# An encoder block on eight cores: gate products of the recurrence from halves, the left branch and the queries ahead of the later gates, and the first pieces of input and weights cut smaller

**Profile.** The page is one execution under the profiler, slowest core; times in us unless marked ns, Lnnn a source line. Parts: engine busy times, 40 slices in busy tenths (PEclk is TensorE's granted clock), DMA queues, the critical chain, the costliest instruction groups (busy, mean ns, idle before and its releaser), DMA issues.

```text
span 201.9 us, 2412 instructions; the slowest of 8 cores (197.7 to 201.9 us)
## 1 busy us (share of the span) xinstructions
PE 190.2 (94%) x928; PEld 100.1 (50%) x928; DVE 77.9 (39%) x154; ACT 77.6 (38%) x134; POOL 27.0 (13%) x64
## 2 busy tenths in 40 slices
PE   8969699999999989998999999899999999999991
PEld 8948488995376343232963332233233334773320
DVE  1466757796120899459993120200101010011102
ACT  4347981327994997598512010103001000120001
POOL 6022002274701215001120000010000000000000
PEclk9999889988888988898889888998889888998889
DMA  4999999999999999999999999999999999999701
GB/s 90 288 306 312 338 333 337 341 331 341 336 344 341 328 360 333 346 346 331 338 323 339 346 329 336 342 315 296 351 357 323 354 336 339 346 338 322 228 11 52
DMA packets 9820, 62.60 MB, mean 310 GB/s; under 512 B 1232, under 2 KB 1360, under 8 KB 2768
## 3 DMA queue, kind: packets, MB, share of 16 engines
q1 hardware_dynamic: 9808, 62.44, 93.2%
HBM read 62.18 MB, written 0.26 MB: 309 GB/s over the span
## 4 chain that ended last, share of the span: by engine, by line
PE 74%; ACT 9%; DMA 7%; DVE 5%; SPq 2%; issue 1%; POOL 0%; DVEq 0%; ACTq 0%
PE ps L1244 21%; PE ps L1099 16%; PE ps L1263 11%; DMA raw<-in_wts 7%; PE ps L1009 6%; PE ps L1075 6%; PE ps L1085 5%; ACT lru L604 2%; PE ps L1196 2%; ACT lru L598 1%; PE ps L1215 1%; ACT L604 1%; PE ps L1111 1%; DVE w_lo L722 1%; SPq L412 1%
## 5 line engine op out<-in xcount | busy, mean ns | idle before, releaser
L1244 PE MATMUL ps<-late,mix 128*64 128x512 f32 (+2 forms) x144 | 22.0, 459 | 0.2 <-DVE mix L953 0.2
L1009 PE MATMUL ps<-x_hl,w_hi 128*128 128x512 f32 x64 | 20.2, 413 | 0.0
L1075 PE MATMUL ps<-xc,gw 128*128 128x512 f32 x32 | 17.4, 687 | 0.0
L705 ACT ACTIVATE s_buf<-ps,st 128x512 f32<-128x512 f32 (+1 forms) x3 | 2.0, 651 | 37.4 <-PE ps L1244 37.4
L1009 PE MATMUL ps<-x_hl,w_lo 128*128 128x512 f32 x32 | 12.4, 418 | 3.8 <-DVE w_lo L722 3.8
L1244 PEld LDWEIGHTS ps<-late,mix 128*64 128x64 f32 x144 | 9.9, 145 | 10.9 <-issue 9.4
L1009 PEld LDWEIGHTS ps<-x_hl,w_hi 128*128 128x128 f32 x64 | 12.7, 199 | 2.7
L1099 PE MATMUL ps<-late,xg 128*64 128x512 f32 x48 | 13.0, 685 | 0.0
L598 ACT ACTIVATE lru<-lru,dec 128x512 f32<-128x512 f32 x16 | 12.2, 818 | 0.0
L594 ACT ACTIVATE lru<-ps,hb 128x512 f32<-128x512 f32 x16 | 10.4, 691 | 2.7 <-PE ps L1075 2.7
L1099 PE MATMUL ps<-raw,xg 128*64 128x128 f32 (+2 forms) x80 | 10.8, 430 | 0.0
(11 more groups left out here) (204 smaller groups left out, 276.5 us busy)
## 6 DMA issues: line engine op xcount, KB each, us to landing
late<-in_wts SPq DMA_DIRECT2D x22, 1024.0 KB, 23.6
raw<-in_wts SPq DMA_DIRECT2D x18, 1024.0 KB, 20.8
lru<-in_wts SPq DMA_DIRECT2D x6, 1024.0 KB, 20.6
gw<-in_wts SPq DMA_DIRECT2D x2, 1024.0 KB, 24.0
xc<-in_wts SPq DMA_DIRECT2D x2, 1024.0 KB, 23.6
xs<-in_wts SPq DMA_DIRECT2D x2, 1024.0 KB, 25.6
small<-in_w_small SPq DMA_DIRECT2D x1, 1280.0 KB, 24.4
raw<-in_xp SPq DMA_DIRECT2D x1, 1024.0 KB, 11.6
```

Source lines behind the costliest of these rows:

```text
L1009: return mm(ps[:, n, :], unit(u, 2)[w][:, i, P * n:P * n + P], x_hl[:, k, x, :], start=start, stop=stop)
L1075: mm(ps[:, gate_bank(pair, part), :], gw[:, d, part, n, :], xc[:, n, :], start=True, stop=True).then_inc(gate_done, 1)
L1244: ins = mm(ps[OWN * side:OWN * side + OWN, bank, at:at + width], h2T[:, j // 2, j % 2, :], raw_slot(l)[:, col:col + width], start=not j, s ...
```

**Starting point.**

| | before |
|---|---|
| median of three runs | 203.76 us |
| the profiled execution's own time | 203.68 us |
| its span on the slowest core (core 0) | 201.9 us |
| TensorE busy | 190.2 us (94%) |
| VectorE busy | 77.9 us (39%) |
| ScalarE busy | 77.6 us (38%) |
| GpSimd busy | 27.0 us (13%) |
| HBM read | 62.18 MB |
| chain of waits: TensorE, ScalarE, transfers, VectorE | 74%, 9%, 7%, 5% |

**Reference program.**

```python
h = rmsnorm(x, norm1_g)
q_a, kv_a, k_rope_raw, lru_x, lru_y, gate_logits = split(h @ w_in)     # all fp32
attn = mla_mixer(q_a, kv_a, k_rope_raw, ...) @ w_o_attn
# rglru_bidir(lru_x, ...):
xc = sum(xp[:, j:j + s, :] * conv_w[j] for j in range(4)) + conv_b      # convolution over tokens
r = sigmoid(einsum('bsnc,rncd->rbsnd', xb, w_r) + b_r)                  # xb: xc in 4 blocks of 128; r: 2 directions
i = sigmoid(einsum('bsnc,rncd->rbsnd', xb, w_i) + b_i)
log_a = -8 * r * softplus(-lam)
u = i * xc * sqrt(-expm1(2 * log_a))
rec = scan_forward(exp(log_a[0]), u[0]) + scan_backward(exp(log_a[1]), u[1])
rec = (gelu(lru_y) * rec) @ w_o_lru
x = x + (sigmoid(g_attn) * attn + sigmoid(g_rec) * rec) @ w_out
h2 = rmsnorm(x, norm2_g)
x = x + (silu(h2 @ w_ffn_gate) * (h2 @ w_ffn_up)) @ w_ffn_down
out = rmsnorm(x, final_g)
```

**Change tried.** The gates' products are made from halves as the LX ones are: ScalarE copies the gate weights (two copies) and the convolution's output (four), GpSimd subtracts for the weights and VectorE for the input, and each product becomes three, which read F32R. The halves lie where two late places of the ring were, and those are loaded again only when all gates are done. On TensorE, QA now stands ahead of pair 0, LY between the pairs 0 to 2, and the queries' transposes after the first half of LY; on ScalarE their copies stand ahead of the later pairs. The last input piece and the second block of LX weights (units 2 and 3) are each cut in two, sent alternately, and split part by part; TensorE starts the products of unit 2 before unit 3 is split.

```diff
+GW_HIGH, XC_HIGH = (1, 3), (2, 4, 5, 6)
...
-X_PIECES = ((0, 1), (1, 1), (2, 2), (4, 4))
-W_PIECES = ((0, 512), (512, 512), (1024, 1024))
+X_PIECES = ((0, 1), (1, 1), (2, 2), (4, 2), (6, 2))
+W_PIECES = ((0, 0, 512), (0, 512, 512), (0, 1024, 1024), (3, 0, 1024), (3, 1024, 1024))
...
-FIRST_HOMES = [0, 1, 2, 3, *LATE]
-RING = [4, 5, 0, 1, 2, 3, *LATE[:2], OLD_GATES, OLD_XC, *LATE[2:4], OLD_LRU[0], OLD_XS, OLD_LRU[1], *LATE[4:6],
-        *OLD_LRU[2:], *LATE[6:]]
+GATE_HALVES = LATE[6:]
+FIRST_HOMES = [0, 1, 2, 3, *LATE[:6]]
+RING = [4, 5, 0, 1, 2, 3, *LATE[:2], OLD_GATES, *GATE_HALVES, OLD_XC, *LATE[2:4], OLD_LRU[0], OLD_XS, OLD_LRU[1],
+        *LATE[4:6], *OLD_LRU[2:]]
...
-        top = (nc.sbuf_usable_end - 8 * 8192) // 64 * 64
+        top = (nc.sbuf_usable_end - 9 * 8192 - 4 * NB * SEGS * SEG) // 64 * 64
...
-        gw = sb("gw", [P, 2, 2, NB, P])
+        xc_hi = at("xc_hi", [P, NB, SEQ], F32R, 6 * 8192)
+        gw_hi = at("gw_hi", [P, 2, 2, NB, P], F32R, 7 * 8192)
+        gw = at("gw", [P, 2, 2, NB, P], F32, 8 * 8192)
+        gw_lo = at("gw_lo", [P, 2, 2, NB, P], F32R, 8 * 8192)
...
-        xs_all = sb("xs", [P, NB * SEGS * SEG])
+        xs_all = at("xs", [P, NB * SEGS * SEG], F32, 9 * 8192)
+        xc_lo = at("xc_lo", [P, NB, SEQ], F32R, 9 * 8192)
...
-                    if slot in LATE:
+                    if slot in GATE_HALVES:
+                        sync.wait_ge(gate_done, 4 * NB)
+                    elif slot in LATE:
...
             sync.dma_start(prm[:, :], prm_d).then_inc(prm_in, 16)
-            for i in range(3):
+            for i in range(5):
                 load_x(i)
-                at, n = W_PIECES[i]
-                sync.dma_start(raw_slot(0)[:, at:at + n], (wp0, wp1, wp2)[i]).then_inc((*first_in, raw_in[0])[i], 16)
-            load_x(3)
-            load(3)
+                l, at, n = W_PIECES[i]
+                sync.dma_start(raw_slot(l)[:, at:at + n], (wp0, wp1, wp2, wp3, wp4)[i]).then_inc(w_in[i], 16)
             sync.dma_start(cst[:, :], cst_d).then_inc(cst_in, 16)
...
+            def weights_low(d):
+                pool.wait_ge(gate_high, GW_HIGH[d])
+                nc.gpsimd.tensor_tensor(gw_lo[:, d, :, :, :], gw[:, d, :, :, :], gw_hi[:, d, :, :, :].bitcast(F32),
+                                        ALU.subtract).then_inc(gw_low, 1)
...
+                if n == 3:
+                    weights_low(0)
                 pool.wait_ge(xl_ready, n + 1)
...
             ins.then_inc(krope_ready, 1)
-            pool.wait_ge(qms_ready, 1)
+            weights_low(1)
+            pool.wait_ge(qms_ready, 2)
             power(stat(QR2), stat(QMS), 1, qr2_ready)
...
+            def w_high(u, at, n, piece, done):
+                act.wait_ge(w_in[piece], 16)
+                nc.scalar.activation(w_part(u, 0)[:, at:at + n], unit_raw(u)[:, at:at + n], ACT.Copy).then_inc(done, 1)
...
             for i in range(2):
                 x_hi(i)
-                act.wait_ge(first_in[i], 16)
-                cols = slice(512 * i, 512 * i + 512)
-                nc.scalar.activation(w_part(0, 0)[:, cols], unit_raw(0)[:, cols], ACT.Copy).then_inc(
-                    (first_half, w_half)[i], 1)
-            state[0] = 1
+                w_high(0, 512 * i, 512, i, (first_half, w_half)[i])
             x_hi(2)
             x_hi(3)
-            hi_next(1)
-            for k in range(4, KD):
-                x_hi(k)
-            hi_next(2)
+            for i in range(2):
+                w_high(1, 512 * i, 512, 2, (first_half, w_half)[i])
+            x_hi(4)
+            x_hi(5)
+            w_high(2, 0, 1024, 3, w_half)
+            x_hi(6)
+            x_hi(7)
+            w_high(3, 0, 1024, 4, w_half)
             act.wait_ge(sp_step, 1)
             nc.scalar.activation(spw[:, 1, :], spw[:, 0, :], ACT.Exp).then_inc(sp_exp, 1)
...
+            def weights_high(d):
+                act.wait_ge(g_in, 16)
+                nc.scalar.activation(gw_hi[:, d, :, :, :], gw[:, d, :, :, :], ACT.Copy).then_inc(gate_high, 1)
+            def input_high(n):
+                act.wait_ge(xc_ready, n + 1)
+                nc.scalar.activation(xc_hi[:, n, :], xc[:, n, :], ACT.Copy).then_inc(gate_high, 1)
             tap(0)
             tap(1)
+            unit_used(act, UNITS_OF["LX"][2])
+            unit_used(act, UNITS_OF["LX"][3])
+            weights_high(0)
+            input_high(0)
+            weights_high(1)
             tap(2)
+            input_high(1)
             tap(3)
...
             for t in range(NT):
                 latent_norm(t)
+            input_high(2)
+            native_done(act, "QA", 0)
+            nc.scalar.activation(q_tm, ps[:, B_Q, 0:P], ACT.Copy).then_inc(qtm_ready, 1)
+            act.wait_ge(qtm_ready, 1)
+            nc.scalar.activation(q_sq, q_tm, ACT.Square, accum_out=stat(QSS)).then_inc(qsq_ready, 1)
+            input_high(3)
             gates(0)
-            gates(1)
             act.wait_ge(kf_ready, 1)
             for t in range(NT):
                 nc.scalar.activation(lat[:, t, :], ps[:, B_KV[t // 2], KVW * (t % 2):KVW * (t % 2) + KVL], ACT.Copy,
                                      scale=stat(KF + t)).then_inc(lat_ready, 1)
-            gates(2)
-            gates(3)
-            native_done(act, "QA", 0)
-            nc.scalar.activation(q_tm, ps[:, B_Q, 0:P], ACT.Copy).then_inc(qtm_ready, 1)
-            act.wait_ge(qtm_ready, 1)
-            nc.scalar.activation(q_sq, q_tm, ACT.Square, accum_out=stat(QSS)).then_inc(qsq_ready, 1)
             act.wait_ge(qss_done, 1)
             for j in range(2):
                 nc.scalar.activation(qaT[:, j, :], ps[:, B_Q, P + j * OWN:P + (j + 1) * OWN], ACT.Copy,
                                      scale=par("gq", j)).then_inc(qaT_ready, 1)
+            gates(1)
             native_done(act, "LY", -1)
             act.wait_ge(rdup_ready, 1)
             nc.scalar.activation(y_tm, ps[:, B_X, 0:256], ACT.Copy, scale=own_rstd).then_inc(y_tm_ready, 1)
+            gates(2)
+            gates(3)
             for pair in range(NB):
                 roots(pair)
...
+            def w_low(u, i):
+                dve.wait_ge((first_half, w_half)[i], u + 1)
+                cols = slice(512 * i, 512 * i + 512)
+                nc.vector.tensor_tensor(w_part(u, 1)[:, cols], unit_raw(u)[:, cols], w_part(u, 0)[:, cols].bitcast(F32),
...
             for i in range(2):
                 x_split(i)
-                dve.wait_ge((first_half, w_half)[i], 1)
-                cols = slice(512 * i, 512 * i + 512)
-                nc.vector.tensor_tensor(w_part(0, 1)[:, cols], unit_raw(0)[:, cols], w_part(0, 0)[:, cols].bitcast(F32),
-                                        ALU.subtract).then_inc((first_ready, w_ready)[i], 1)
-            state[0] = 1
+                w_low(0, i)
             x_split(2)
             x_split(3)
+            w_low(1, 0)
+            w_low(1, 1)
+            state[0] = 2
+            x_split(4)
+            x_split(5)
             lo_next(1)
-            for k in range(4, KD):
-                x_split(k)
-            lo_next(2)
...
+            def xc_low(n):
+                dve.wait_ge(gate_high, XC_HIGH[n])
+                nc.vector.tensor_tensor(xc_lo[:, n, :], xc[:, n, :], xc_hi[:, n, :].bitcast(F32),
+                                        ALU.subtract).then_inc(xc_split, 1)
             scaled(0)
             scaled(1)
+            scaled(2)
             conv(0)
-            scaled(2)
+            scaled(3)
             conv(1)
-            scaled(3)
+            xc_low(0)
             conv(2)
+            xc_low(1)
             conv(3)
+            xc_low(2)
+            xc_low(3)
             def gated_input(pair):
...
+            for u in range(2):
+                for i in range(2):
+                    pe.wait_ge(x_high, 2 * u + i + 1)
+                    pe.wait_ge((first_half, w_half)[i], u + 1)
+                    for n in range(NB):
+                        lru_in_by(lx[u], i, n, 0, 0, start=not u and not i)
+                    pe.wait_ge(x_ready, 2 * u + i + 1)
+                    for n in range(NB):
+                        lru_in_by(lx[u], i, n, 0, 1)
+                    if not u:
+                        pe.wait_ge((first_ready, w_ready)[i], u + 1)
+                        for n in range(NB):
+                            ins = lru_in_by(lx[u], i, n, 1, 0)
+                if u:
+                    for i in range(2):
+                        pe.wait_ge((first_ready, w_ready)[i], u + 1)
+                        for n in range(NB):
+                            ins = lru_in_by(lx[u], i, n, 1, 0)
...
+            pe.wait_ge(x_ready, 6)
             for i in range(2):
-                pe.wait_ge(x_high, i + 1)
-                pe.wait_ge((first_half, w_half)[i], 1)
-                for n in range(NB):
-                    lru_in_by(lx[0], i, n, 0, 0, start=not i)
-                pe.wait_ge(x_ready, i + 1)
-                for n in range(NB):
```

(118 more changed lines are left out.)

3 lines of the change are left out of this document (1 added, 2 removed).

**Effect.** Faster: a run takes 1.1% less time than it did.

| | before | after |
|---|---|---|
| median | 204.31 us (202.97 to 206.11, 15 runs) | 201.72 us (200.93 to 205.65, 15 runs) |
| ratio | | 0.9888, 95% interval 0.9859 to 0.9917 |
| profiled execution, its span | 203.68 us, 201.9 us (core 0) | 201.61 us, 199.8 us (core 5) |
| TensorE, VectorE, ScalarE, GpSimd busy | 190.2, 77.9, 77.6, 27.0 us | 185.3, 83.0, 81.3, 32.3 us |
| HBM read | 62.18 MB | 62.18 MB |

The changed kernel is about 2.3 us (1.1%) faster. Forecast had been 4.1 us. Interval and ratio leave out the executions in which one die was slower.

What follows compares the result with a forecast made beforehand. Bounds on the changed stretch: the second left-branch weight block's landing at the start, ScalarE's pace from 47 us. Roots 3.1 us sooner plus 1.0 us from gates gave 4.1 us: 203.8 to 199.7 us, range 197.8 to 202.3.

Steps and rivals of the forecast that it cites:

- The transfers allow it: End of kernel: transfers done near 190.5 us, TensorE near 197, so about 5.5 us winnable before the last weights bound it.
- The latents end some 3.9 us sooner: Start: 16 of 48 products move ahead of the last landing, 3.8 us; one 1.2 us subtraction leaves; about 1.1 us given back.
- The other half of the step: Start, before the latents: squares, power and diagonal can't keep up with the earlier products and give back about 1.1 us.
- ScalarE starts its gates near 47.6 us, as before: First gates: convolution at most 2 to 3 us sooner, 2.8 us of subtractions in it; roots 3.1 us sooner.
- about 1.0 us is saved: Last three gate pairs on the path: one-pass products instead of four-pass ones save about 1.0 us.
- the sum of 4.1 us up to the FFN: Roots 3.1 us sooner plus 1.0 us from the last gate pairs, taken off the whole time: 203.8 to 199.7 us.
- The rival: ScalarE's 4.6 us of new copies and new subtractions delay norms and gates beyond the wait's gain: 205 us; slower: 0.06.

**Why the prediction was off.**

Forecast had been 4.1 us less, measured were 2.3. The main cause of the measured outcome: the change moves TensorE's work forward by more than it gains at the end, and the landing of the last weights takes most of the rest. On the timed chip the FFN began 3.3 us sooner in the mean of the cores (4.5 us on the latest, 131.8 to 127.3 us), and the last product came 0.6 us sooner in the mean (195.8 to 195.2 us), 2.0 us on the latest core (197.9 to 195.9 us). Of the 2.7 us of the mean lead that were lost in the FFN, 1.8 us are idle time of TensorE, nearly all of it behind transfers (0.1 us before, 2.0 us after), and 0.9 us are the same products taking longer, 66.2 us without the idle time before and 67.1 us after, at a mean granted clock of 0.869 and 0.864. In the changed kernel every core made its last product 1.9 to 2.2 us behind its last landing, at 192.5 to 193.8 us; before the change the landings were at 190.9 to 194.4 us. That fewer bytes and not less work move such an end was shown on another chip, on cores with a granted clock of 0.98 or more: 201.0 us for the kernel before (16 cores) and 195.8 us with 2 MB of its weights not loaded (2 cores); 200.2 us for the changed kernel with the gates' products whole (6 cores) and 194.8 us with 2 MB less (18 cores). At a clock of 0.85 the same 2 MB did nothing to the kernel before (206.0 and 206.0 us). And on a third chip a core of the kernel before (half of one FFN block's products left out) that began its FFN 14.5 us sooner than another ended 0.9 us sooner, 2.0 us behind its last landing. On the timed chip itself the kernel with fewer bytes was not run; there the waits for transfers and the equal gaps of eight cores speak for it.

**The step that failed: "The transfers allow it: they are done near 190.5 us, TensorE near 197, so about 5.5 us can be won before the last weights bound the end."** The 190.5 us rest on a mean DMA share of 0.11 over 190 to 197 us on core 0 of the kernel before. In windows of 1 us the share there is 0.53, 0.13, 0.07, 0.06 and then 0: the bulk is done at 191 us, but one of 16 engines still carries data to nearly 194 us, and the last increment came at 194.4 us. Behind it stand 2.0 us more until the last product. So core 0 had 3.6 - 2.0 = 1.6 us to win, not 5.5, and three cores nothing. The Trainium skill's page "DMA: Bandwidth & Descriptors", section "Why a DMA increments its semaphore by 16 and not by 1", says that the engines of a transfer finish independently and that only the full 16 means that all data has landed. The trace agrees: on the changed kernel's slowest core the sixteenth increments of the last three weight transfers came at 191.3, 192.6 and 193.8 us, each 2.4 us behind the fifteenth, and the last products were released at 193.88 us. On other cores the engines finished together, on core 4 within 0.1 us, and the last landing was still at 192.9 us.

**"The latents end some 3.9 us sooner."** Mis-sized: 2.0 us in the mean of the cores (46.1 to 44.2 us), 3.1 us on core 0. The early start worked, TensorE ran from 13.94 us without a gap to 28.25 us. But the forecast read its price from core 0, where TensorE had waited 3.8 us for the low halves of these weights; on core 5 it had waited 1.9 us. And a product took 0.26 us and not 0.24, at a granted clock of 0.81 over 20 to 30 us on all cores. The other half of the step was right in kind: squares, power and diagonal couldn't keep up, and the copy of the norm's row for the convolution came only 0.8 us sooner (33.7 to 32.9 us).

**"ScalarE starts its gates near 47.6 us, as before."** Wrong: 2.0 us later than before (47.3 to 49.4 us in the mean). With a convolution that begins 0.8 us sooner and VectorE's subtractions in it, the high half of the convolution's last block, which ScalarE copies ahead of its first gate, is done after 49 us. So the roots were 1.8 us sooner in the mean (64.7 to 62.9 us) and not 3.1, although the wait of 2.85 us for the queries did go in full. On core 0 they were 3.1 us sooner, but by other terms than forecast: first gate 0.8 us later, the stretch from there to the roots 3.9 us shorter.

**Of the last three pairs of gates "about 1.0 us is saved".** Too little: from the roots of the first direction to those of the second another 2.0 us went (the latter came 3.8 us sooner, 87.7 to 83.9 us). Before, ScalarE waited 1.76 us for pair 7's products behind the merge gates' weights; now it runs pairs 6 and 7 without a wait. This and the steps above nearly cancel, so that the sum of 4.1 us up to the FFN was near the truth (3.3 us in the mean, 4.5 on the latest core), which is luck, as two of its terms were off by 1.0 us or more; and its passing on to the end was not.

**The rival: the new copies and subtractions cost more than the wait gives, 205 us.** They did push the first gates back, by 2.0 us, as it said; the wait that went and the later pairs gave back more.

**The parts.** With the gates' products whole and all else of the change kept, the kernel was at 0.9983 (0.9955 to 1.0011) of the kernel before, on a chip whose cores mostly had a clock of 0.85. There the halves are what the change gains: with 2 MB less in both, 205.8 us a core without them and 203.4 us with them at that clock. On the timed chip the parts were not separated.

**What to carry to other kernels.**

Where transfers run at a full share from start to end, work out the floor first, for every core: the last landing (the sixteenth increment), not the time at which the mean share falls, plus what must follow it. A lead that TensorE wins upstream counts only up to that floor, and waits for transfers in the trace come into view only once it is reached. And a change should be judged at the clock that the chip grants, and at the stage in which it grants it: at 0.85 this one was worth 3.3 us to a core, while at 0.98 or more, on another chip, only fewer bytes brought a core more than 1 us.

**What the runs showed of the hardware that wasn't expected.**

- Two products that write rows 0 to 63 and 64 to 127 of one bank, from weights of 64 columns, run side by side: 16 records and 8 records both took 4.38 us, at a granted clock of 0.81. The Trainium skill's page "TensorEngine Tiling (Array Packing)", section "Key Properties", says that different tiles can load weights and multiply in parallel; the trace agrees.
- A granted clock of 0.81 of full speed, so between the levels of 1.2 and 2.4 GHz, held for most of the execution on the chips of the experiments, and on most cores came back to full speed near the end. Where it fell between 16 and 20 us (0.96 in that window) and came back between 175 and 180 us (kernel before with 2 MB less, core 0), the stretch from the FFN's start to the last product took 65.4 us; where it fell between 30 and 36 us (0.99 in that window) and came back only after 195 us (changed kernel with 2 MB less, core 0, no wait for a transfer in it), it took 69.8 us. So at a low clock a lead at the FFN's start can shrink without any wait. Why it falls and returns when it does is open. The lines are of the latter core, with the columns as above:

```profile
30.00:36.00 6.00, 5.87 (x39) 5.59 (x40) 5.10 (x19) 2.86 (x4) 2.41 (x12) 0.99 0.99 331
36.00:40.00 4.00, 4.00 (x27) 4.00 (x26) 3.93 (x5) 2.49 (x4) 3.71 (x4) 0.81 1.00 328
...
190.00:195.00 5.00, 5.00 (x23) 1.85 (x23) 0.56 (x1) 0.00 (x0) 0.00 (x0) 0.81 0.00 2
195.00:200.00 5.00, 4.05 (x18) 1.20 (x14) 0.50 (x1) 0.81 (x3) 0.00 (x0) 0.95 0.00 0
```

The Trainium skill's page "TensorE: Matmul & The Clock Gate", section "Part 1: The HAM clock gate", says of its peak-current limiter that it takes the whole die down; in these runs pairs of cores went down, and the measurement decides.
- Some cores had, besides, a stretch at 0.50 (1.2 GHz) in the first 34 us: core 0 of the kernel before from 23.4 us on, after a wait of 1.92 us and 1 us of products (0.50 over 23.5 to 26.5 us, 1.00 again over 27 to 30 us), and core 4 of the changed kernel over 30.5 to 33.5 us. These were the two cores whose FFN began latest, 131.8 and 127.3 us; how much of that the stretch explains was not separated.
